# Down products of the expert stage: one plain fp32 matmul in place of three of rounded parts, on one Trainium2 core

## Chip, cores and metric

The kernel runs on one core of one Trainium2 chip. The metric is the device time of one execution in microseconds (us); lower is better.

## The reference, cut to what matters

The reference is one layer of a streaming encoder for 512 prompt frames and 32 sample frames (544 tokens, width 2048): a mixer of three branches, then PEER, an expert layer with 16384 experts of which each token takes 128 (8 heads times 16), then a last RMSNorm. The change lies in PEER's second half:

```python
u = jnp.take(u_tab, it, axis=0)
vsel = jnp.take(v_tab, it, axis=0)
a = jnp.einsum('td,tkd->tk', xt, u)
c = gt * jax.nn.gelu(a, approximate=False)
return jnp.einsum('tk,tkd->td', c, vsel)
```

All of it is float32. For the first 416 tokens (TD) the kernel doesn't gather: it computes the products with all 16384 experts densely. The gates are zero where an expert isn't chosen, so the dense coefficient `c = gate * gelu(up)` (16384 x 416) times the whole table `peer_v` (16384 x 2048) gives the same sum. The other 128 tokens are done with gathered rows.

## The kernel before, in words

All weights, the two expert tables among them, come from memory as a stream of "pieces" in the order of use, one piece being 128 x 1024 float32, 512 KB, that is eight 128 x 128 blocks. `load_piece` (L198) issues a piece's DMA from SyncE into `raw`, a ring of four (RING). `split_piece` (L213) on GpSimd makes two fp32r tensors of it: `w_hi`, the rounded piece (L218), and `w_lo`, the rest (L221), each a ring of four. `use_piece` (L234) on TensorE does three fp32r matmuls for each block and each slice of the moving operand: hi by hi (L248), hi by lo (L250), lo by hi (L252). `piece_used` counts the pieces that TensorE is done with, `split_done` those that are split. A piece's load waits until the split three places before it is done, and a split waits until the piece in its place of the fp32r rings is used.

The stages around the change are these. `stage_gates` (L2746) computes the dense gates beside the last up products. At its end VectorE multiplies the first four coefficient blocks (`weigh_first`), ScalarE rounds them (`round_first`), and VectorE takes the rests (`rest_first`).

`stage_experts` (L2906) is the down product: 32 sets G of four expert blocks (VSET), each set eight pieces and sixteen output blocks j. For each j TensorE adds up four blocks c in one of four PSUM banks (4 + j % 4), a call with a 416 column moving operand for each c, 32 x 16 x 4 = 2048 calls of the triple. VectorE adds each finished bank to `ex_y` in SBUF (L3121), which frees the bank. During set G it also makes the coefficients of set G + 1: `weigh` (L3094, gate times up), then after ScalarE's rounding (L3050) `rest` (L3099). The terms of a set, `up` and `gate`, are loaded by DMAs from ScalarE's queue (L3039, L3041), 832 KB each.

Beside this, GpSimd gathers 128 times 1 MB of `peer_v` rows for the other 128 tokens (three buffers, `Sparse.gather`, L2427). VectorE adds each, scaled, into PSUM banks 0 to 3 (`add_down`, L2450), five to a set from set 1 on. After set 26 these are turned by sixteen PE transposes (L3017). The last set is followed by the norm's sum (L3024, L3027), the reciprocal (L3145), the scaling on GpSimd and VectorE and the stores.

At the start of the stage SyncE's queue issues the four loads of `ex_y` (1088 KB each) with the loads of the next three pieces between them.

Plain fp32 matmuls stand elsewhere in the kernel before: in GLA (L1153, L1166, L1170, moving operand 512 columns), in the memory attention (L1834, 256 columns) and in the norm sums of the query heads (L2504, 272 columns; `sums`, 8 heads x 2 x 2 calls = 32 calls). GLA's L1153 is called twice in each of five blocks of four heads, 40 calls.

Of the kernel before, what the change touches and what calls it, by code (L numbers as in the profile page):

```python
# [8 lines left out]
F32 = mybir.dt.float32  # L9
F32R = mybir.dt.float32r  # L10
# [151 lines left out]
class Core:  # L162
# [72 lines left out]
    def use_piece(self, pe, slot, i, blocks, first_k=0, frees=True):  # L235

        pe.wait_ge(self.split_done, i + 1)
        for kk, (accs, his, los, first, last, *more) in enumerate(blocks, first_k):  # L240
            before, done = more or (None, None)
            if before and needed(before[1]):
                pe.wait_ge(before[0], before[1])
            at = self.halves_at(slot)
            hi = self.whi[:, at, kk * P:(kk + 1) * P]
            lo = self.wlo[:, at, kk * P:(kk + 1) * P]
            for acc, x in zip(accs, his):
                pe.matmul(acc, hi, x, start=first, stop=False)  # L248
# [2464 lines left out]
class Coefs:  # L2713


    ALL_AT, HI_AT, LO_AT = 187648, 194304, 207616

    def __init__(self, core, sparse):
        self.core, self.sparse = core, sparse
        placed = lambda name, n, at, dt: core.nc.alloc_sbuf_tensor_at(f"ex_{name}", [P, n, TD], dt, offset=at)  # L2720
        self.all = placed("c", VSET, self.ALL_AT, F32)
        self.hi, self.lo = placed("c_hi", 2 * VSET, self.HI_AT, F32R), placed("c_lo", 2 * VSET, self.LO_AT, F32R)
        self.weighed, self.hi_done, self.lo_done = [core.sem(f"ex_{n}") for n in ("weighed", "hi_done", "lo_done")]
# [9 lines left out]

    def round_first(self, act, c):
        act.wait_ge(self.weighed, c + 1)
        act.activation(self.hi[:, c, :], self.all[:, c, :], ACT.Copy).then_inc(self.hi_done, 1)

    def rest_first(self, dve, c):
        if c == 0:
            dve.wait_ge(self.sparse.dotted, SLOTS)  # L2740
        dve.wait_ge(self.hi_done, c + 1)
        dve.tensor_tensor(self.lo[:, c, :], self.all[:, c, :], self.hi[:, c, :].bitcast(F32),
                          ALU.subtract).then_inc(self.lo_done, 1)


def stage_gates(core, up, sparse, coefs, hi, lo):  # L2746
# [15 lines left out]
    with ExitStack() as ctx:  # L2762
# [21 lines left out]
        def _(pool):  # L2784
# [4 lines left out]
            for n, i in enumerate(range(AT_UP_GATES + AHEAD, AT_DOWN + AHEAD)):  # L2789
# [3 lines left out]
                core.split_piece(pool, i % RING, i, i // RING)  # L2793
# [34 lines left out]
        def _(dve):  # L2828
# [28 lines left out]
            coefs.weigh_first(dve, 0)  # L2857
            for c in range(1, VSET):
                coefs.weigh_first(dve, c)
                coefs.rest_first(dve, c - 1)  # L2860
            coefs.rest_first(dve, VSET - 1)

        @block.scalar
        def _(act):
# [16 lines left out]
            for q in range(G_TILES):  # L2881
# [3 lines left out]
                for n in range(STEPS):  # L2885
# [16 lines left out]
                    last = group == TD // GROUP - 1  # L2902
                    if last:
                        for c in range(VSET - 1):
                            coefs.round_first(act, c)
                    for p in evict_after[q][n]:  # L2906
                        if p % 2:
                            b = UP_SELECT + UP_TILE * q + p // 2
                            up.scalar(act, b // 2, b % 2)
                            if last and p == 9:  # L2910
                                coefs.round_first(act, VSET - 1)
        core.ended = {"tensor": (core.piece_used, AT_DOWN), "scalar": (up.ready, N_KEYS),
                      "vector": (coefs.lo_done, VSET)}


def stage_experts(core, sparse, coefs, up_blocks):
# [10 lines left out]
    REST_AT = {j: (c,) for c, j in enumerate((8, 9, 11, 12))}  # L2927
    FIRST_WEIGH_AT = {j: (c,) for c, j in enumerate((8, 9, 10, 11))}
    FIRST_REST_AT = {j: (c,) for c, j in enumerate((10, 11, 12, 13))}
    with ExitStack() as ctx:  # L2930
# [3 lines left out]
        c_all, c_hi, c_lo = coefs.all, coefs.hi, coefs.lo  # L2934
# [9 lines left out]
        weighed, hi_done, lo_done = coefs.weighed, coefs.hi_done, coefs.lo_done  # L2944
# [23 lines left out]
        def _(pool):  # L2968
            s = 0
            for i in range(AT_DOWN + AHEAD, N_PIECES):  # L2970
                while s < SLOTS and add_piece(s - GATHERS) + 2 <= i - AT_DOWN - RING:
                    if s == 0:
                        pool.wait_ge(*ended["tensor"])
                        pool.wait_ge(*ended["scalar"])
                        pool.wait_ge(*ended["vector"])
                        for parity in range(2):
                            pool.wait_ge(sparse.gates_stored[parity], 16 * ((G_TILES + 1 - parity) // 2))
                            pool.wait_ge(up_blocks.stored[parity], 16 * (N_KEYS // 2))
                    sparse.gather(pool, "v", buf, s, sparse.summed)
                    s += 1  # L2980
                if i == AT_DOWN + AHEAD:
                    pool.wait_ge(lo_done, VSET)
                core.split_piece(pool, i % RING, i, i // RING)
# [6 lines left out]
        def _(pe):  # L2990
            def values(G, parity):
                first = isinstance(G, int) and G <= 1
                if isinstance(G, int) and G == 1:
                    pe.wait_ge(added, KD * G - 3)
                if not first:
                    pe.wait_ge(lo_done, VSET * G + VSET)
                for piece in range(SET_PIECES):
                    blocks = []
                    for half in range(2):
                        j = 2 * piece + half  # L3000
                        free = (added, KD * G + j - 3)
                        for c in range(VSET):
                            s = VSET * parity + c
# [4 lines left out]
                    core.use_piece(pe, (AT_DOWN + piece) % RING, down_at(G) + piece, blocks)  # L3008
# [22 lines left out]
        def _(act):  # L3031
# [50 lines left out]
        def _(dve):  # L3082
# [5 lines left out]
            def weigh(G, c):  # L3088
# [22 lines left out]
            for G in range(N_SETS):  # L3111
                for j in range(KD):
# [10 lines left out]
                    if G < LAST:  # L3123
                        for c in (WEIGH_AT if G else FIRST_WEIGH_AT).get(j, ()):
                            weigh(G + 1, c)
                        for c in (REST_AT if G else FIRST_REST_AT).get(j, ()):
                            rest(G + 1, c)
# [215 lines left out]
```

## Time and profile before

| what | value |
|---|---|
| time, median of 2 runs | 4910.3 us (4909.67 to 4910.93) |
| span of the profiled execution | 4916.6 us |
| PE busy | 4838.2 us, 98% |
| DVE, POOL, ACT busy | 3264.3, 2844.3, 1497.5 us |
| granted TensorE clock, mean | 0.994 |

The profiled execution has no other time of its own than its span, which is 6.3 us above the median of the runs. PE is TensorE's matmuls, PEld its weight loads, DVE is VectorE, ACT ScalarE, POOL GpSimd, SP SyncE. The end of a matmul is modelled and reaches into the next one, so the time that a matmul costs in a dense row of them is read from starts, or from a count in a window, not from its mean duration.

### The profile page before, as it was taken

The page shows a single profiled execution, that of the slowest core. Times are in us where ns is not written, and L with a number is a line of the kernel's source. Part 1 is how long each engine was busy: PE and PEld are TensorE (multiplying, and loading weights), DVE is VectorE, ACT ScalarE, POOL GpSimd, SP SyncE. Part 2 cuts the span into 40 slices and gives each one's busy share as a digit, 9 for nine tenths or more (in the row PEclk, how much of TensorE's full clock was granted, in tenths as well). Part 3 has the DMA queues.
Part 4 walks back from the last instruction along what each step waited for, and adds up shares of the span by engine and source line. Part 5 has one row for each costly group of instructions (what it writes and reads, how often), then busy time and mean ns, then how long its engine had stood idle before and what let it go on. Part 6 is the DMA issues. An engine that isn't in the chain of part 4 may idle for free.

```text
span 4916.6 us, 78844 instructions
## 1 busy us (share of the span) xinstructions
PE 4838.2 (98%) x32224; PEld 4723.2 (96%) x32224; DVE 3264.3 (66%) x4242; ACT 1497.5 (30%) x2899; POOL 2844.3 (58%) x1650
## 2 busy tenths in 40 slices
PE   8999999999999999999999999999999999999998
PEld 8999999999998879998999999999999999999998
DVE  5877777774423534217577777666666899999855
ACT  5333333332423432102312126666662000000001
POOL 7200000003333435555277879998997999999976
PEclk9999999999999999999999999999999999999999
DMA  7334334335343536523444449999998888888852
GB/s 275 116 126 131 126 127 128 124 127 149 107 155 127 205 131 229 186 91 128 131 141 141 141 157 333 337 335 336 335 333 295 302 315 305 305 313 302 314 181 104
DMA packets 343207, 1013.06 MB, mean 206 GB/s; under 512 B 39728, under 2 KB 132112, under 8 KB 307232
## 3 DMA queue, kind: packets, MB, share of 16 engines
q1 hardware_dynamic: 165776, 526.23, 32.0%
q0 software_dynamic: 36864, 268.45, 14.5%
q10 hardware_dynamic: 140208, 213.34, 12.1%
q8 instruction: 256, 4.19, 0.3%
q14 instruction: 103, 0.84, 0.1%
HBM read 882.26 MB, written 126.76 MB: 205 GB/s over the span
## 4 chain that ended last, share of the span: by engine, by line
PE 91%; DVE 4%; DMA 2%; ACT 1%; POOL 1%; issue 1%; ACTq 0%; POOLq 0%; DVEq 0%; SPq 0%
PE ps L248 21%; PE ps L252 21%; PE ps L250 21%; PE ps L761 7%; PE ps L762 7%; PE ps L760 7%; PE ps L2821 1%; PE ps L1153 1%; PE ps L1593 1%; PE ps L1170 1%; DMA ex_gate<-gate 0%; DVE in_sums L681 0%; PE ps L1559 0%; PE ps L2516 0%; PE ps L1856 0%
## 5 line engine op out<-in xcount | busy, mean ns | idle before, releaser
L218 POOL TENSOR_SCALAR w_hi<-w_raw 128x1024 fp32r<-128x1024 f32 x678 | 788.7, 1163 | 1908.5 <-PE ps L762 1079.7
L221 POOL TENSOR_TENSOR w_lo<-w_raw,w_hi 128x1024 fp32r<-128x1024 f32 x678 | 1695.8, 2501 | 56.5
L248 PE MATMUL ps<-h_hi,w_hi 128*128 128x416 f32 (+1 forms) x3552 | 1051.1, 330 | 1.0 <-ACT later_beside L410 1.0
L252 PE MATMUL ps<-h_hi,w_lo 128*128 128x416 f32 (+1 forms) x3552 | 1034.3, 326 | 0.0
L250 PE MATMUL ps<-h_lo,w_hi 128*128 128x416 f32 (+1 forms) x3552 | 1026.4, 323 | 0.0
L248 PE MATMUL ps<-ex_c_hi,w_hi 128*128 128x416 f32 x2048 | 719.4, 351 | 4.5 <-DVE ex_y L3121 2.5
L252 PE MATMUL ps<-ex_c_hi,w_lo 128*128 128x416 f32 x2048 | 723.8, 353 | 0.0
L250 PE MATMUL ps<-ex_c_lo,w_hi 128*128 128x416 f32 x2048 | 716.2, 350 | 0.0
L248 PEld LDWEIGHTS ps<-h_hi,w_hi 128*128 128x128 f32 x3552 | 622.8, 188 | 8.9 <-issue 4.8
L250 PEld LDWEIGHTS ps<-h_lo,w_hi 128*128 128x128 f32 x3552 | 622.2, 188 | 6.2
L252 PEld LDWEIGHTS ps<-h_hi,w_lo 128*128 128x128 f32 x3552 | 619.9, 188 | 2.4
L760 PE MATMUL ps<-in_t_hi,w_hi 128*128 128x272 f32 x1472 | 423.8, 288 | 1.2 <-ACT rows_out L889 1.2
L762 PE MATMUL ps<-in_t_hi,w_lo 128*128 128x272 f32 x1472 | 424.1, 288 | 0.0
L761 PE MATMUL ps<-in_t_lo,w_hi 128*128 128x272 f32 x1472 | 423.9, 288 | 0.0
L3121 DVE TENSOR_TENSOR ex_y<-ps,ex_y 128x416 f32<-128x416 f32 x512 | 295.1, 583 | 188.1 <-PE ps L252 179.2
L2438 DVE SCALAR_TENSOR_TENSOR g_sb_u_rows<-g_sb_u_rows,ps 128x2048 f32<-128x2048 f32 x128 | 292.2, 2283 | 180.7 <-DMA g_sb_u_rows<-peer_u,sp_expert 173.0
L248 PEld LDWEIGHTS ps<-ex_c_hi,w_hi 128*128 128x128 f32 x2048 | 385.2, 188 | 8.4 <-DVE ex_y L3121 3.7
L250 PEld LDWEIGHTS ps<-ex_c_lo,w_hi 128*128 128x128 f32 x2048 | 385.7, 188 | 6.3
L252 PEld LDWEIGHTS ps<-ex_c_hi,w_lo 128*128 128x128 f32 x2048 | 385.0, 188 | 2.5
L3050 ACT ACTIVATE ex_c_hi<-ex_c 128x416 fp32r<-128x416 f32 x124 | 68.6, 553 | 1035.1 <-DVE ex_c L3094 1031.8
L740 DVE TENSOR_TENSOR w_lo<-in_sums,w_hi 128x1024 fp32r<-128x1024 f32 x184 | 225.4, 1226 | 206.9 <-ACT w_hi L718 204.5
L762 PE MATMUL ps<-h_hi,w_lo 128*128 128x272 f32 x1200 | 346.1, 288 | 0.0
(373 smaller groups left out, 9258.2 us busy)
## 6 DMA issues: line engine op xcount, KB each, us to landing
w_raw<-weights SPq DMA_DIRECT2D x906, 512.0 KB, 4.0
up<-up_out ACTq DMA_DIRECT2D x128, 208.0 KB, 6.6
gate<-g_sb_g ACTq DMA_DIRECT2D x13, 2048.0 KB, 13.4
proj<-rows_out ACTq DMA_DIRECT2D x97, 272.0 KB, 2.9
ex_up<-up ACTq DMA_DIRECT2D x16, 832.0 KB, 6.9
ex_gate<-gate ACTq DMA_DIRECT2D x16, 832.0 KB, 16.9
sp_first<-proj ACTq DMA_DIRECT2D x48, 272.0 KB, 3.6
sp_first<-up ACTq DMA_DIRECT2D x15, 832.0 KB, 7.2
```

Of the source, the lines that this page charges most:

```text
L218: pool.tensor_scalar(self.whi[:, to, :], self.raw[:, slot, :], 1.0, 1.0, ALU.mult, ALU.mult).then_inc(self.hi_done, 1)
L221: pool.tensor_tensor(self.wlo[:, to, :], self.raw[:, slot, :], self.whi[:, to, :].bitcast(F32), ALU.subtract).then_inc(self.split_done, 1)
L248: pe.matmul(acc, hi, x, start=first, stop=False)
L250: pe.matmul(acc, hi, x, start=False, stop=False)
L252: mm = pe.matmul(acc, lo, x, start=False, stop=last)
L740: dve.tensor_tensor(self.core.wlo[:, slot, :], self.source(name), self.core.whi[:, slot, :].bitcast(F32), ALU.subtract).then_inc(self.did_ ...
L760: pe.matmul(out, hi, x_hi(k), start=k == 0, stop=False)
L761: pe.matmul(out, hi, x_lo(k), start=False, stop=False)
L762: mm = pe.matmul(out, lo, x_hi(k), start=False, stop=k == PIECE_K - 1)
L2438: dve.scalar_tensor_tensor(row_of_slot, row_of_slot, 1.0, self.token_rows, ALU.mult, ALU.mult, accum_out=self.dot[:, s:s + 1]).then_inc(se ...
L3050: act.activation(c_hi[:, s, :], c_all[:, c, :], ACT.Copy).then_inc(hi_done, 1)
L3121: dve.tensor_tensor(y[:, j, 0:TD], ps[:, 4 + j % 4, 0:TD], y[:, j, 0:TD], ALU.add).then_inc(added, 1)
```

## The change

In the expert stage TensorE does one plain fp32 matmul for each block, with the loaded weights (`raw`) as they are and the unrounded coefficients. Nothing is split there: GpSimd's two operations per piece, ScalarE's rounding and VectorE's rests are gone, also those for the first set in the gates stage. The coefficients are kept in two parities of one float32 tensor. A load of a piece from AT_DOWN + 4 on waits until TensorE has used the piece that had its place. GpSimd is left with the gathers, which wait for TensorE's progress (`block_ready`) and for a free buffer.

```diff
     def load_piece(self, sp, slot, i):
 
-        if needed(i - RING + 1):
+        if i - RING >= AT_DOWN:
+            sp.wait_ge(self.piece_used, i - RING + 1)
+        elif needed(i - RING + 1):
             sp.wait_ge(self.split_done, i - RING + 1)
...
+    def use_whole_piece(self, pe, slot, i, blocks):
+
+        pe.wait_ge(self.raw_loaded[slot], 16 * (i // RING + 1))
+        for kk, (acc, x, first, last, before, done) in enumerate(blocks):
+            if before and needed(before[1]):
+                pe.wait_ge(before[0], before[1])
+            mm = pe.matmul(acc, self.raw[:, slot, kk * P:(kk + 1) * P], x, start=first, stop=last)
+            if done:
+                mm.then_inc(done, 1)
+        mm.then_inc(self.piece_used, 1)
...
-            s = 0
-            for i in range(AT_DOWN + AHEAD, N_PIECES):
-                while s < SLOTS and add_piece(s - GATHERS) + 2 <= i - AT_DOWN - RING:
...
-                core.split_piece(pool, i % RING, i, i // RING)
...
+            for s in range(SLOTS):
+                if s >= GATHERS:
+                    pool.wait_ge(block_ready, add_piece(s - GATHERS) - 1)
+                sparse.gather(pool, "v", buf, s, sparse.summed)
...
-                first = isinstance(G, int) and G <= 1
-                if isinstance(G, int) and G == 1:
+                if G:
                     pe.wait_ge(added, KD * G - 3)
-                if not first:
-                    pe.wait_ge(lo_done, VSET * G + VSET)
...
-                            blocks.append(([ps[:, 4 + j % 4, 0:TD]], [c_hi[:, s, :]], [c_lo[:, s, :]], c == 0,
-                                           c == VSET - 1, (lo_done, VSET * G + c + 1) if first and j == 0 else
+                            blocks.append((ps[:, 4 + j % 4, 0:TD], c_all[:, VSET * parity + c, :], c == 0, c == VSET - 1,
+                                           (weighed, VSET * G + c + 1) if j == 0 else
...
-                for c in range(VSET if G else 0):
-                    s = VSET * (G % 2) + c
-                    act.wait_ge(weighed, VSET * G + c + 1)
-                    if needed(G - 1):
-                        act.wait_ge(core.piece_used, down_at(G - 1))
-                    act.activation(c_hi[:, s, :], c_all[:, c, :], ACT.Copy).then_inc(hi_done, 1)
...
-                if needed(G):
-                    dve.wait_ge(lo_done, VSET * (G - 1) + c + 1)
-                dve.tensor_tensor(by_tile(c_all[:, c, :]), by_tile(up[parity][:, c, :]),
+                dve.tensor_tensor(by_tile(c_all[:, VSET * parity + c, :]), by_tile(up[parity][:, c, :]),
                                   gate[parity][:, :, c * G_TILE:(c + 1) * G_TILE], ALU.mult).then_inc(weighed, 1)
 
-            def rest(G, c):
-                dve.wait_ge(hi_done, VSET * G + c + 1)
-                dve.tensor_tensor(c_lo[:, VSET * (G % 2) + c, :], c_all[:, c, :],
-                                  c_hi[:, VSET * (G % 2) + c, :].bitcast(F32), ALU.subtract).then_inc(lo_done, 1)
```

## Rows read from the trace of the kernel before

**Rows 1.** The page: span, busy time of the engines, and the chain by engine.
```profile
span 4916.6 us, 78844 instructions
PE 4838.2 (98%) x32224; PEld 4723.2 (96%) x32224; DVE 3264.3 (66%) x4242; ACT 1497.5 (30%) x2899; POOL 2844.3 (58%) x1650
PE 91%; DVE 4%; DMA 2%; ACT 1%; POOL 1%; issue 1%; ACTq 0%; POOLq 0%; DVEq 0%; SPq 0%
```

**Rows 2.** Windows of the expert stage: PE, PEld, DVE, ACT, POOL, clock, DMA, GB/s.
```profile
4000.00:4300.00 300.00, 300.00 (x1590) 297.25 (x1589) 277.57 (x243) 18.29 (x33) 287.08 (x175) 1.00 0.86 307
4300.00:4600.00 300.00, 300.00 (x1591) 297.25 (x1590) 279.98 (x240) 17.71 (x32) 287.13 (x174) 1.00 0.86 310
```

**Rows 3.** Groups by line and shape: two of the three down matmuls (busy, mean ns, idle before).
```profile
L252 PE MATMUL ps<-ex_c_hi,w_lo 128*128 128x416 f32 x2048 | 723.8, 353 | 0.0
L248 PE MATMUL ps<-ex_c_hi,w_hi 128*128 128x416 f32 x2048 | 719.4, 351 | 4.5 <-DVE ex_y L3121 2.5 <-DVE ex_c_lo L3099 1.8
```

**Rows 4.** Timeline of PE in GLA, plain fp32 with 512 columns (start us, us).
```profile
1568.07 1.88 PE L1153 MATMUL ps<-gla_sb_v_tok,gla_sb_k_tok 128*128 128x512 f32 x4
1569.78 1.02 PE L1166 MATMUL ps<-gla_sb_v_tok,gla_sb_att 128*128 128x512 f32 x2
1570.64 1.88 PE L1170 MATMUL ps<-gla_sb_state,gla_sb_q 128*128 128x512 f32 x4
...
1583.52 1.88 PE L1170 MATMUL ps<-gla_sb_state_in,gla_sb_q_sample 128*128 128x512 f32 x4
```

**Rows 5.** Window of that stretch: PE, clock, DMA share, GB/s.
```profile
1568.07:1583.52 15.45, 15.45 (x39) 1.00 0.05 18
```

**Rows 6.** Timeline of PE in the memory attention: plain fp32 with 256 columns.
```profile
1370.96 1.03 PE L1834 MATMUL ps<-ma_sb_k,ma_sb_q 128*128 128x256 f32 x4
```

**Rows 7.** Tile ma_sb_k: min/median/max ns, first and last start.
```profile
L1834 PE MATMUL ps<-ma_sb_k,ma_sb_q x64: 377/379/382, 1371.0 to 1489.7; 128*128 128x256 f32 x64
```

**Rows 8.** Groups by line and shape: plain fp32 matmuls, 40 and 32 calls.
```profile
L1153 PE MATMUL ps<-gla_sb_v_tok,gla_sb_k_tok 128*128 128x512 f32 x80 | 37.8, 595 | 0.0
L2504 PE MATMUL ps<-sel_sb_sq,const_sb 128*128 128x272 f32 x64 | 16.1, 394 | 0.0
```

**Rows 9.** First and last start of a down matmul (tile ex_c_hi; min/median/max ns).
```profile
L248 PE MATMUL ps<-ex_c_hi,w_hi x2048: 347/352/548, 3721.5 to 4892.1; 128*128 128x416 f32 x187
```

**Rows 10.** Windows at the start of the expert stage, columns as in Rows 2.
```profile
3740.00:3750.00 10.00, 10.00 (x55) 9.92 (x54) 0.95 (x2) 0.00 (x0) 8.16 (x6) 1.00 1.06 382
3750.00:3760.00 10.00, 8.02 (x33) 7.11 (x32) 8.82 (x8) 1.65 (x3) 9.65 (x6) 0.83 1.07 380
3760.00:3780.00 20.00, 17.48 (x81) 16.14 (x81) 15.29 (x19) 1.70 (x4) 14.37 (x10) 0.91 0.79 279
```

**Rows 11.** The chain of waits at the start of the stage (start us, us).
```profile
3729.81 21.35 DMA ex_gate<-gate
```

**Rows 12.** Loads of weight pieces in the expert stage, issue to landing.
```profile
DMA to landing us min/median/max: 3.1/4.9/17.3
```

**Rows 13.** DMA issues of the expert stage: the gathers, median us to landing.
```profile
ex_v_rows<-peer_v,sp_expert POOLq DMA_INDIRECT x128, 8.4
```

**Rows 14.** Groups of the expert stage, 3720 to 4893: other engines.
```profile
L221 POOL TENSOR_TENSOR w_lo<-w_raw,w_hi 128x1024 fp32r<-128x1024 f32 x254 | 627.6, 2471 | 21.2
L2450 DVE SCALAR_TENSOR_TENSOR ps<-ex_v_rows,sp_dot,ps 128x2048 f32<-128x2048 f32 x127 | 297.5, 2343 | 6.4 <-DMA ex_v_rows<-peer_v,sp_expert 6.2
L3121 DVE TENSOR_TENSOR ex_y<-ps,ex_y 128x416 f32<-128x416 f32 x512 | 295.1, 583 | 188.1 <-PE ps L252 179.2 <-DMA ex_y<-x 8.4
L218 POOL TENSOR_SCALAR w_hi<-w_raw 128x1024 fp32r<-128x1024 f32 x253 | 291.7, 1153 | 58.0 <-PE ps L252 47.5 <-DMA w_raw<-weights 6.2 <-issue 0.5
L3099 DVE TENSOR_TENSOR ex_c_lo<-ex_c,ex_c_hi 128x416 fp32r<-128x416 f32 x124 | 193.1, 1557 | 0.0
L3094 DVE TENSOR_TENSOR ex_c<-ex_up,ex_gate 128x416 f32<-128x416 f32 x64 | 114.6, 1790 | 8.6 <-DMA ex_gate<-gate 8.6
```

**Rows 15.** The chain behind the last down matmul.
```profile
4893.34 0.72 DVE ex_squares L3108
```

More of the change, by code:

```diff
@@ L2713 @@
 class Coefs:
-    ALL_AT, HI_AT, LO_AT = 187648, 194304, 207616
+    AT = 194304
     def __init__(self, core, sparse):
         self.core, self.sparse = core, sparse
[L2720 to L2723, printed above, removed]
+        self.all = core.nc.alloc_sbuf_tensor_at("ex_c", [P, 2 * VSET, TD], F32, offset=self.AT)
+        self.weighed = core.sem("ex_weighed")
     def weigh_first(self, dve, c):
@@ L2732, in weigh_first @@
                           self.sparse.first_gate[:, :, c * G_TILE:(c + 1) * G_TILE], ALU.mult).then_inc(self.weighed, 1)
[L2734 to L2743, printed above, removed]
 def stage_gates(core, up, sparse, coefs, hi, lo):
@@ L2792, in _ @@
                     s += 1
-                core.split_piece(pool, i % RING, i, i // RING)
+                if i < AT_DOWN:
+                    core.split_piece(pool, i % RING, i, i // RING)
             while s < SLOTS:
@@ L2856, in _ @@
                 s += 1
-            coefs.weigh_first(dve, 0)
-            for c in range(1, VSET):
+            for c in range(VSET):
                 coefs.weigh_first(dve, c)
-                coefs.rest_first(dve, c - 1)
-            coefs.rest_first(dve, VSET - 1)
         @block.scalar
@@ L2901, in _ @@
                                        g[:, parity, 0:VSET, :], ACT.Copy).then_inc(sparse.first_gate_copied, 1)
[L2902 to L2905, printed above, removed]
                     for p in evict_after[q][n]:
@@ L2909, in _ @@
                             up.scalar(act, b // 2, b % 2)
-                            if last and p == 9:
-                                coefs.round_first(act, VSET - 1)
         core.ended = {"tensor": (core.piece_used, AT_DOWN), "scalar": (up.ready, N_KEYS),
-                      "vector": (coefs.lo_done, VSET)}
+                      "vector": (coefs.weighed, VSET)}
 def stage_experts(core, sparse, coefs, up_blocks):
@@ L2926, in stage_experts @@
     WEIGH_AT = {j: (c,) for c, j in enumerate((0, 2, 4, 6))}
-    REST_AT = {j: (c,) for c, j in enumerate((8, 9, 11, 12))}
     FIRST_WEIGH_AT = {j: (c,) for c, j in enumerate((8, 9, 10, 11))}
-    FIRST_REST_AT = {j: (c,) for c, j in enumerate((10, 11, 12, 13))}
     with ExitStack() as ctx:
@@ L2933, in stage_experts @@
         gate = [sparse.first_gate, sb("gate", [P, G_TILES, VSET * G_TILE])]
-        c_all, c_hi, c_lo = coefs.all, coefs.hi, coefs.lo
+        c_all = coefs.all
         y = sb("y", [P, KD, T])
@@ L2943, in stage_experts @@
         terms_loaded = [sem(f"terms_loaded{s}") for s in range(2)]
-        weighed, hi_done, lo_done = coefs.weighed, coefs.hi_done, coefs.lo_done
+        weighed = coefs.weighed
         block_ready, added = sem("block_ready"), sem("added")
@@ L2968, in _ @@
         def _(pool):
-            s = 0
-            for i in range(AT_DOWN + AHEAD, N_PIECES):
-                while s < SLOTS and add_piece(s - GATHERS) + 2 <= i - AT_DOWN - RING:
[L2972 to L2983, printed above, removed]
+            pool.wait_ge(*ended["tensor"])
+            pool.wait_ge(*ended["scalar"])
+            pool.wait_ge(*ended["vector"])
+            for parity in range(2):
+                pool.wait_ge(sparse.gates_stored[parity], 16 * ((G_TILES + 1 - parity) // 2))
+                pool.wait_ge(up_blocks.stored[parity], 16 * (N_KEYS // 2))
+            for s in range(SLOTS):
+                if s >= GATHERS:
+                    pool.wait_ge(block_ready, add_piece(s - GATHERS) - 1)
+                sparse.gather(pool, "v", buf, s, sparse.summed)
             pool.wait_ge(copied_by_act, 1 + POOL_SCALED)
@@ L3002, in values @@
                         for c in range(VSET):
-                            s = VSET * parity + c
-                            blocks.append(([ps[:, 4 + j % 4, 0:TD]], [c_hi[:, s, :]], [c_lo[:, s, :]], c == 0,
-                                           c == VSET - 1, (lo_done, VSET * G + c + 1) if first and j == 0 else
+                            blocks.append((ps[:, 4 + j % 4, 0:TD], c_all[:, VSET * parity + c, :], c == 0, c == VSET - 1,
+                                           (weighed, VSET * G + c + 1) if j == 0 else
                                            None if c else ended["scalar"] if G == 0 and j == 2 else free,
                                            block_ready if c == VSET - 1 and half == 0 else None))
-                    core.use_piece(pe, (AT_DOWN + piece) % RING, down_at(G) + piece, blocks)
+                    core.use_whole_piece(pe, (AT_DOWN + piece) % RING, down_at(G) + piece, blocks)
             def both(q):
@@ L3125, in _ @@
                             weigh(G + 1, c)
-                        for c in (REST_AT if G else FIRST_REST_AT).get(j, ()):
-                            rest(G + 1, c)
                     elif j >= 2:
```

## The prediction

> **What bounds the kernel now.** I read the page first. TensorE is busy for 98% of the span and makes 91% of the chain that ended last; VectorE is at 66%, GpSimd at 58% [rows 1]. Such means hide stages, so the next view is the windows of the expert stage, where the whole change lies. In two stretches of 300 us TensorE is busy for all of it, at the full clock (1.00, the 2.4 GHz level), and begins 1590 + 1591 matmuls [rows 2]. One matmul of the triple thus costs 600 / 3181 = 188.6 ns, start to start, and one call of three 565.9 ns. The mean durations of 351 to 353 ns in the groups [rows 3] are not that price, since each end reaches into the next matmul. The same groups show 4.5 us of idle before the first of the triples and none before the last [rows 3]: TensorE waits for nobody. But two others are close behind: GpSimd is busy for 287 of 300 us and VectorE for 278 to 280, the DMA engines at 0.86 [rows 2]. So the stage is bound by TensorE, with the splitting on GpSimd hidden just below it.
>
> **What the change does to TensorE.** The 2048 triples go: 2048 x 3 x 188.6 = 1159 us (with the unrounded quotient). In their place stand 2048 calls of a plain fp32 matmul with 416 columns. The first question is how many instructions such a call is. L1153 has 40 calls and 80 matmuls in the trace, L2504 has 32 calls and 64 [rows 8], so a call is two instructions, each with its own weight load, and the change adds 4096 matmuls for 6144.
>
> The second question is the time of one. No plain fp32 matmul of 416 columns stands in the trace, but there are dense rows of them with more and with fewer columns. In GLA, from 1568.07 to 1583.52 us, 36 matmuls of 512 columns start (4 + 2, then three times 4 + 4 + 2, of which the first rows and the end stand in the group) [rows 4], at the full clock [rows 5]: 15.45 / 36 = 429.2 ns each. That is 1024 columns' time at 2.4 GHz (426.7 ns) and 2.5 ns: two cycles a column. With 256 columns, four of them take 1.03 us from the first start to the last end [rows 6]. With the 0.379 us that the last of them has by itself [rows 7], three steps are left of 217 ns each. Between 217.0 at 256 and 429.2 at 512 lies 349.6 at 416; scaled down from 512 by 2 / 2.4 ns a column it is 349.2. I take 349.1, and the call costs 698.2 ns against 565.9: 1.23 times as much. Four passes of a column's time replace three passes that are each 15.3 ns longer than 416 columns at 2.4 GHz (173.3 ns). Added: 4096 x 349.1 = 1430 us. **Net: +271 us**, all of it on the path that sets the end, since TensorE idles nowhere in the stage.
>
> The bounds of the price: the low one is 217 ns, the nearest row below, as if 160 columns more were free (889 us, net -270); the high one is 429.2, the row above (1758 us, net +599). The two rows are so well in line with their column counts that I keep 346.7 (832 columns' time alone) to 352 for the likeliest case, -10 to +12 us.
>
> The Trainium skill bears on this in "TensorE: Matmul & The Clock Gate", section "Wait — 56ns, not 53.3ns?": a warm matmul costs its N columns at 2.4 GHz and about 2.5 ns. By that rule the triple would cost 3 x 175.8 ns, the stage before 1080 us, and the change +350 us. This case's windows disagree for the fp32r matmuls (188.6, not 175.8) [rows 2] and agree for the plain ones if a column counts double (429.2) [rows 4]. The measured rows decide.
>
> **The start of the stage.** From the first down matmul at 3721.5 to the end of the last's own time at 4892.6 (the last L248 starts at 4892.1, two more follow) [rows 9] are 1171.1 us. Of these 1159 are matmuls, 1.7 are the sixteen transposes, and some 10.5 remain. They lie between 3750 and 3780: 33 + 81 matmuls where 159 would fit, with a granted clock of 0.83 and 0.91 [rows 10], the engine having paused before it. The cause stands in the chain: the gate terms of set 1 take 21.35 us to land, until 3751.2 [rows 11]; VectorE waits 8.6 us for them [rows 14] while banks stay full, then does its products and rests in a row. With the change set 0 takes 44.7 us instead of 36.2 (64 x 698.2 ns), and the first wait for a bank that hangs on these terms, that of output block 13, comes at 3721.5 + 13 x 2.79 = 3757.8 instead of 3751. The rests between are gone too. Against it, the gathers now start as soon as the last stage's stores have landed, which is when the terms' load starts (3729.8) [rows 11], 3 MB at once, beside the terms, the four `ex_y` loads and the pieces, in a stretch where the DMA engines were at 1.06 and 382 GB/s already [rows 10]. Before, they stood on GpSimd behind the splits of nine pieces. And the loads of `ex_y` 1 to 3 now stand on SyncE's queue behind loads that wait for pieces 0, 1 and 2 to be used, 5.6 us apart; output blocks 4, 8 and 12 need them 11.2 us apart, so they are in time. Bounds: the terms land at 3751 as before (nothing lost, 10.5 us gained), or some 10 us later (all of it kept). I take 3.5 us left: **-7 us**.
>
> **Does the stream of weights keep up.** A piece is freed only when TensorE has used it; three others, 3 x 5.59 = 16.8 us, then cover its load. A landing takes 4.9 us in the median, 17.3 at most [rows 12], and the worst are those at the start. Per set 8 pieces, 1.7 MB of terms and five gathers are 11.1 MB, in 44.7 us 249 GB/s against 307 now [rows 2]. So no steady wait; if every load of a piece were as late as the worst, 0.5 us a piece, 126 us, is the upper bound, and I take 0. A gather takes 8.4 us [rows 13] and its slot comes round every three output blocks, 8.4 us, with three buffers: hidden.
>
> **What goes on the other engines.** GpSimd loses 253 splits of 1.15 + 2.47 us, 919 us in all, VectorE 193 us of rests, ScalarE its roundings [rows 14]. All of it lay beside the busy TensorE, so it is worth nothing here. VectorE has for a set 16 x 0.58 + 5 x 2.34 + at most 4 x 1.79 = 28 us of work in 44.7 [rows 14]. In the gates stage the four roundings and rests lie beside up products; the first down matmul follows the last up product without a gap today, so nothing is gained there: 0. After the last down matmul the chain is a sum of squares, the norm and the scaling, from 4893.34 [rows 15] to the end at 4916.6; GpSimd has been free before, and this stays at 24 us: 0.
>
> **The sum.** +271 - 7 = +264 us. The profiled span of 4916.6 would become 5181. Its 6.3 us above the median of the runs I take as the same after: 4910.3 + 264 = **5174 us**.
>
> **Rivals.**
> (a) The extra 15.3 ns of an fp32r matmul belong not to its format but to the change of weights under a loaded memory (DMA share 0.86). Then plain ones would pay them too: 4096 x 362 = 1483 us, +324 - 7, so 5227 us. For it: the rows of GLA stand where the DMA share is 0.05 [rows 5]. Against it: they load new weights for every matmul as well, and the two pay 2.5 ns. Chance 0.08.
> (b) The start goes worse: gathers, terms and pieces collide, sets 0 and 1 run dry in two or three places, 10 to 25 us beyond the forecast: about 5192. For it the 1.06 of the windows [rows 10], against it the slower draw of everything else. Chance 0.09.
> (c) The other side, one mechanism: the plain matmul with weights straight from `raw` takes one cycle a column in this shape, so two instructions at 188.6 ns. Then 2048 x 2 x 188.6 = 773 us of matmuls; the point from which the change is no loss is 283 ns an instruction. The DMA engines would bind then: a set of 24.1 us wants 11.1 MB, at the 382 GB/s seen at most in these windows 29 us for the 26 sets with gathers and 24.1 for six, 899 us in all: -272 us, about 4640. For it speaks only that no matmul of this very shape is in the trace; both plain rows speak against. Chance 0.02.
> (d) The change doesn't do what it says, in that something still sets a longer step: a wait that empties TensorE once a set long enough for the lower clock level. Four calls at half the clock in each of 32 sets cost 32 x 4 x 0.7 = 89 us: 5263 us. For it: the new wait for the banks at a set's head (`added`); against it: the same wait, on VectorE that has more air. Chance 0.03.
>
> **How the numbers follow.** The forecast has 0.78, with a range of its own of 5160 to 5190: 346.7 to 352 ns an instruction, a start that keeps none or all of its 10.5 us. The range takes in (b) as well and is 5158 to 5205; (a), (c) and (d) lie outside with 0.13. A measurement of this kernel tells 2% (98 us) from no change; faster by more has 0.02, within it 0.01 (half-way prices), slower 0.97.
>
> **What would show it.** Right: a down group of 4096 plain matmuls, a window in mid-stage with 2.86 starts a us and the clock at 1.00; from first to last down matmul 1435 us; GpSimd busy only with gathers; DMA share near 0.70. The start: fewer than 5 us of idle of TensorE, the gate terms landing by 3757. Wrong: 2048 matmuls instead of 4096, a step of 362 or of 189 ns, idle of TensorE put down to weight loads, or an idle at each set's head.

## The result, and the profile after

The kernel after takes 5178.9 us (median of 2 runs, 5178.73 to 5179.15) against 4910.3: +268.6 us, a ratio of 1.0546 with a 95% interval of 1.0515 to 1.0576. Forecast were 5174 us. A second measurement, 4 runs of the same kernel beside 13 of the kernel before on the same chip, gave 5174.8 against 4914.0 us: +260.8 us, a ratio of 1.0539 (1.0522 to 1.0557).

The page of the kernel after, its span, busy times and the share of the chain by engine, answering to [rows 1]:

```profile
span 5176.7 us, 73697 instructions
PE 5100.9 (99%) x30176; PEld 4346.8 (84%) x30176; DVE 2953.6 (57%) x4114; ACT 1426.6 (28%) x2771; POOL 1898.6 (37%) x1138
PE 93%; DVE 3%; DMA 2%; POOL 1%; ACT 1%; issue 1%; ACTq 0%; POOLq 0%; DVEq 0%; SPq 0%
```

TensorE has 2048 matmuls fewer (30176 against 32224) and is busy 263 us longer. GpSimd lost 946 us of work, VectorE 311, and nothing of that shows in the time. The windows in mid-stage, in the columns of [rows 2]:

```profile
4000.00:4300.00 300.00, 300.00 (x860) 163.21 (x859) 151.47 (x168) 0.00 (x0) 31.71 (x33) 1.00 0.73 253
4300.00:4600.00 300.00, 300.00 (x861) 163.23 (x860) 149.67 (x168) 0.00 (x0) 32.77 (x34) 1.00 0.72 249
4600.00:4900.00 300.00, 300.00 (x861) 163.28 (x860) 151.16 (x168) 0.00 (x0) 30.65 (x32) 1.00 0.70 243
```

TensorE is busy throughout, at the same clock, with little more than half the matmuls of [rows 2]. The counts are not quite starts: a window also counts a matmul that began before it and still runs at its edge. The price of one is therefore read from a row without a pause. The timeline of the kernel after has one that takes in all of mid-stage, up to the transposes (start us, us):

```profile
3756.99 1170.67 PE L266 MATMUL ps<-ex_c,w_raw 128*128 128x416 f32 x3352 [0.77 <-DVE ex_y L3090]
```

Less the 0.51 us of its last matmul, 3351 steps take 1170.2 us: 349.2 ns each. In the kernel before, five sets follow the transposes, 320 triples. From the second matmul of the first triple to that of the last are 957 steps:

```profile
4711.48 0.35 PE L250 MATMUL ps<-ex_c_lo,w_hi 128*128 128x416 f32 x1
4892.26 0.35 PE L250 MATMUL ps<-ex_c_lo,w_hi 128*128 128x416 f32 x1
```

That is 188.9 ns each, where the prediction has 188.6 from the counts of [rows 2]. The share of the DMA engines fell from 0.86 to between 0.70 and 0.73. The group of the down matmul in the page, with its idle time, answers to [rows 3]:

```profile
L266 PE MATMUL ps<-ex_c,w_raw 128*128 128x416 f32 x4096 | 1430.8, 512 | 0.8 <-DVE ex_y L3090 0.8
```

There are 4096 of them for 2048 calls. The mean of 512 ns is again a modelled end and not the price. Their first and last start, and the operation on VectorE that makes the coefficients, from the view of the tile `ex_c` of the kernel after (durations are minimum, median, maximum in ns), against [rows 9] and the last line of [rows 14]:

```profile
L266 PE MATMUL ps<-ex_c,w_raw x4096: 512/512/617, 3719.7 to 5152.4; 128*128 128x416 f32 x196
L3067 DVE TENSOR_TENSOR ex_c<-ex_up,ex_gate x64: 579/582/594, 3755.8 to 5083.6; 128x416 f32<-128x416 f32 x64
```

The stage, from the first start to the last plus 0.35 us (one step), is 1433.0 us against 1171.1: +261.9. Its head lies 1.8 us earlier, and from the last matmul to the end are 24.0 us in both. So the profiled spans differ by 260.1 us, all of it made in the stage. The medians of two runs each differ by 268.6. Single executions scatter: in the profiled executions here the first down matmul starts anywhere from 3714.1 to 3726.8 us, and the unchanged kernel after alone has 3719.7 in one and 3714.1 in another, with a stage of 1433.0 and 1433.6 us. The +260.8 of the larger second measurement is close to the +261.9 of the stage.

The chain of waits at the start of the stage (start us, us), against [rows 11]:

```profile
3726.42 29.40 DMA ex_gate<-gate
3755.89 0.46 issue
3756.35 0.60 DVE ex_y L3090
3756.99 43.22 PE ps L266 x123
```

The gate terms of set 1 take 8 us longer from issue to landing than before (29.4 against 21.35), at 3755.8, and still cost TensorE 0.8 us only. And the weight pieces in the stage, issue to landing, against [rows 12]:

```profile
DMA to landing us min/median/max: 3.0/4.1/12.1
```

No piece is later than the 16.8 us that three others cover.

### The profile page after: what moved, and what is told of

The parts are those of the page before. It is cut to its first block, busy times and chain, and to the rows that moved or that the text cites. A ratio compares the mean times of both kernels' runs of the same rounds, so it can differ in the third digit from the quotient of the medians.

```text
span 5176.7 us, 73697 instructions
## 1 busy us (share of the span) xinstructions
PE 5100.9 (99%) x30176; PEld 4346.8 (84%) x30176; DVE 2953.6 (57%) x4114; ACT 1426.6 (28%) x2771; POOL 1898.6 (37%) x1138
## 4 chain that ended last, share of the span: by engine, by line
PE 93%; DVE 3%; DMA 2%; POOL 1%; ACT 1%; issue 1%; ACTq 0%; POOLq 0%; DVEq 0%; SPq 0%
PE ps L266 27%; PE ps L250 13%; PE ps L254 13%; PE ps L252 13%; PE ps L774 7%; PE ps L775 7%; PE ps L773 7%; PE ps L2822 1%; PE ps L1166 1%; PE ps L1606 1%; DMA ex_gate<-gate 1%; PE ps L1183 1%; DVE in_sums L694 0%; PE ps L1572 0%; POOL w_lo L223 0%
## 5 line engine op out<-in xcount | busy, mean ns | idle before, releaser
L266 PE MATMUL ps<-ex_c,w_raw 128*128 128x416 f32 x4096 | 1430.8, 512 | 0.8 <-DVE ex_y L3090 0.8
L266 PEld LDWEIGHTS ps<-ex_c,w_raw 128*128 128x128 f32 x4096 | 778.1, 190 | 652.4 <-issue 651.0
L220 POOL TENSOR_SCALAR w_hi<-w_raw 128x1024 fp32r<-128x1024 f32 x422 | 494.3, 1171 | 1840.6 <-PE ps L775 1079.7
L223 POOL TENSOR_TENSOR w_lo<-w_raw,w_hi 128x1024 fp32r<-128x1024 f32 x422 | 1063.3, 2520 | 35.2
L2440 POOL DMA_INDIRECT ex_v_rows<-peer_v,sp_expert x128 | 123.1, 961 | 1055.0 <-DVE ps L2463 947.9
L774 PE MATMUL ps<-h_lo,w_hi 128*128 128x272 f32 x1200 | 346.0, 288 | 0.0
L773 PE MATMUL ps<-h_hi,w_hi 128*128 128x272 f32 x1200 | 345.5, 288 | 0.0
L2463 DVE SCALAR_TENSOR_TENSOR ps<-ex_v_rows,sp_dot,ps 128x2048 f32<-128x2048 f32 x127 | 298.1, 2347 | 0.0
```

The source lines that it names most:

```text
L220: pool.tensor_scalar(self.whi[:, to, :], self.raw[:, slot, :], 1.0, 1.0, ALU.mult, ALU.mult).then_inc(self.hi_done, 1)
L223: pool.tensor_tensor(self.wlo[:, to, :], self.raw[:, slot, :], self.whi[:, to, :].bitcast(F32), ALU.subtract).then_inc(self.split_done, 1)
L266: mm = pe.matmul(acc, self.raw[:, slot, kk * P:(kk + 1) * P], x, start=first, stop=last)
L773: pe.matmul(out, hi, x_hi(k), start=k == 0, stop=False)
L774: pe.matmul(out, hi, x_lo(k), start=False, stop=False)
L2463: dve.scalar_tensor_tensor(self.token_rows, buf[:, s % GATHERS, :], c, self.token_rows, ALU.mult, ALU.add).then_inc(self.summed, 1)
```

## Experiments: is it the format of the matmul, or what was built around it

**The triple in the new stage.** Everything as after, but three fp32r matmuls for each block, on the fp32r tensors left over from the last up product. The down product's weights are therefore not the right ones; only its time is of use. The tensor of the coefficients is declared fp32r, which the cut leaves out.

```diff
-            mm = pe.matmul(acc, self.raw[:, slot, kk * P:(kk + 1) * P], x, start=first, stop=last)
+            ws = (self.whi, self.whi, self.wlo)
+            for n, w in enumerate(ws):
+                mm = pe.matmul(acc, w[:, slot, kk * P:(kk + 1) * P], x, start=first and n == 0, stop=last and n == len(ws) - 1)
```

Expected:

> The kernel after, with three fp32r matmuls for each block again, on the fp32r tensors left over from the last up product (so the down product's weights are not the right ones), and nothing split in the stage. Everything else (ring of four, waits for used pieces, gathers) is as after. Theory 1, the price of the plain format is the whole loss: 6144 matmuls at 188.6 ns, 3.18 us for six... in a mid-stage window of 300 us 1590 starts, and the time falls back to 4902 us (4895 to 4912), the start of the stage giving a few us less than before. Theory 2, the new waits and the ring of four that is freed only by TensorE cost part of it: the time stays above 4950 us and TensorE idles for weights in mid-stage.

Measured: 4916.9 us (10 runs), ratio to before 1.0008 (0.9998 to 1.0017). Its windows, columns as above:

```profile
3750.00:3760.00 10.00, 6.52 (x34) 5.76 (x32) 0.59 (x1) 0.00 (x0) 0.00 (x0) 1.00 1.06 388
3760.00:3780.00 20.00, 14.25 (x61) 13.91 (x62) 7.16 (x14) 0.00 (x0) 0.00 (x0) 0.74 0.82 261
4000.00:4300.00 300.00, 300.00 (x1590) 297.62 (x1589) 185.10 (x210) 0.00 (x0) 40.17 (x42) 1.00 0.85 305
```

The count of mid-stage is that of [rows 2] again and with it the whole time, so the four-deep ring, the waits for used pieces and the new order of the gathers cost nothing in mid-stage. One thing was off: I expected 4902 us, with a better start than before. The start is worse: the stage takes 1174.6 us (3726.8 to 4901.4) against 1171.1, the clock falls to 0.74 as shown above, and the group of the hi products has 9.2 us of idle time against the 4.5 of [rows 3]:

```profile
L268 PE MATMUL ps<-ex_c,w_hi 128*128 128x416 f32 x4096 | 1104.7, 351 | 9.2 <-DVE ex_y L3092 7.2 <-DMA w_raw<-weights 2.0
```

A set takes 36.3 us again while the first three gathers go out at once. The plain kernel, with 44.7 us a set, has 0.8 us of this idle; the next run, with 37.9 us a set, shows that the length of the set makes the difference.

**Fewer columns.** The kernel after with 352 moving columns; the last 64 dense tokens get no new down product.

```diff
-                            blocks.append((ps[:, 4 + j % 4, 0:TD], c_all[:, VSET * parity + c, :], c == 0, c == VSET - 1,
+                            blocks.append((ps[:, 4 + j % 4, 0:352], c_all[:, VSET * parity + c, 0:352], c == 0, c == VSET - 1,
```

Expected:

> The kernel after with 352 instead of 416 moving columns in the plain matmul (the last 64 of the dense tokens get no new down product). Theory 1, two cycles a column and 2 ns: 4096 matmuls at 295 ns, 219 us less than after, 4960 us. Rival, a cost of the instruction that is not in its columns (weight load or the read of the raw piece): the step stays at 349 ns and the time at 5179 us; half-way would be some 5070.

Measured: 4964.4 us (4 runs), ratio to before 1.0109 (1.0092 to 1.0126). The mid-stage window:

```profile
4000.00:4300.00 300.00, 300.00 (x1015) 192.66 (x1014) 177.33 (x199) 0.00 (x0) 37.17 (x39) 1.00 0.82 297
```

The price of one again from a row without a pause, that after the transposes, 639 steps and a last matmul of 0.46 us:

```profile
4747.61 189.50 PE L266 MATMUL ps<-ex_c,w_raw 128*128 128x352 f32 x640
```

295.8 ns a matmul, 53.3 less for 64 columns less: 0.83 ns a column, two cycles at 2.4 GHz. With that the price of the plain matmul is its columns and 2.5 ns. The time is 4 us above the 4960 expected. The sets are shorter, and the start suffers as in the run before: TensorE waits 6.7 us for a bank, and between 3750 and 3760 us the granted clock is 0.67.

**And the triple with fewer columns.** The first experiment with 384 columns; the last 32 dense tokens get no new down product. The edit is the one above with 384.

Expected:

> The first run of the unsplit triple with 384 instead of 416 moving columns (the last 32 dense tokens get no new down product). What are the 15.3 ns that an fp32r matmul takes beyond its columns? Theory A, a cost added to each matmul: the step falls by 32 columns' time, 13.3 ns, to 175.3 ns, and the time by 82 us to 4835 us. Theory B, a floor from its weight load, which the trace shows as 188 ns long: the step stays at 188.6 ns and the time at 4917 us.

Measured: 4837.0 us (4 runs). In the window of mid-stage:

```profile
4000.00:4300.00 300.00, 300.00 (x1710) 300.00 (x1710) 197.25 (x223) 0.00 (x0) 42.99 (x45) 1.00 0.90 330
```

From the first to the last lo product after the transposes are 957 steps again:

```profile
4643.33 0.34 PE L268 MATMUL ps<-ex_c,w_lo 128*128 128x384 f32 x1
4811.34 0.33 PE L268 MATMUL ps<-ex_c,w_lo 128*128 128x384 f32 x1
```

175.6 ns a matmul, 13.3 less for 32 columns less: one cycle a column, and 15.6 ns stay. Between 384 and 416 columns they are added to each fp32r matmul and are no floor of 188 ns. What they are is not shown by this; that the plain format doesn't pay them is (349.2 ns is 832 columns' time and 2.5 ns). Nor do they hang on the load of the memory: the 188.9 ns of the kernel before were read where the DMA engines are at 0.35, and the 4923 matmuls counted from 3780.0 to 4709.4 us, where they are at 0.85, give the same once the one or two running at the edge are taken off.

## Experiments: what the other engines' work is worth

**Splitting kept beside the plain matmul.** The kernel after, with GpSimd doing for each piece two operations of the old size again, on tensors that nobody reads. The gathers stand between them in GpSimd's queue, so the first three are issued at 3735, 3745 and 3751 us and not at 3727 to 3729.

```diff
+            for i in range(AT_DOWN, N_PIECES):
...
+                pool.wait_ge(block_ready, i - AT_DOWN + 1)
+                pool.tensor_scalar(core.whi[:, to, :], core.wlo[:, to, :].bitcast(F32), 1.0, 1.0, ALU.mult,
+                                   ALU.mult).then_inc(core.hi_done, 1)
+                pool.wait_ge(core.hi_done, i + 1)
+                pool.tensor_tensor(core.wlo[:, to, :], core.wlo[:, (to + 1) % RING, :].bitcast(F32),
+                                   core.whi[:, to, :].bitcast(F32), ALU.subtract).then_inc(core.split_done, 1)
```

Expected:

> The kernel after, with GpSimd doing two operations of 128 x 1024 for each piece again (on the fp32r rings that nobody reads now, so the result is the same). Theory 1, the removed splitting lay beside TensorE and was worth nothing: 5179 us (5171 to 5187), though VectorE's coefficient products go back from 582 ns to about 1.8 us and GpSimd is busy for over 200 of 300 us. Rival, the quiet GpSimd hides part of the price of the plain matmul (SBUF traffic, a VectorE that is late with a bank): over 5195 us.

Measured: 5174.4 us (4 runs), ratio to before 1.0530 (1.0514 to 1.0546), the kernel after to within its interval. Its window and its coefficient products:

```profile
4000.00:4300.00 300.00, 300.00 (x860) 163.21 (x859) 155.66 (x167) 0.00 (x0) 222.78 (x142) 1.00 0.73 253
```
```profile
L3077 DVE TENSOR_TENSOR ex_c<-ex_up,ex_gate x64: 576/862/2237, 3753.4 to 5084.6; 128x416 f32<-128x416 f32 x64
```

GpSimd is busy for 223 of 300 us again and the time doesn't move: the splitting lay beside TensorE. TensorE has no idle time at all in the down group here, as in the run with the gathers held back, below, which fits their later issue. My 1.8 us for the coefficient products was too much. They run at 0.86 us in the median and up to 2.4 (2.2 in the group shown), against a median of 0.58 in all runs where GpSimd only gathers and 1.79 in the mean before [rows 14].

**GpSimd relieved in the kernel before.** All three products are kept; ScalarE rounds the pieces from the twelfth on, up to the last five.

```diff
+            def round_piece(i):
+                slot, to = i % RING, core.halves_at(i % RING)
+                if i == ACT_FROM:
+                    act.wait_ge(core.split_done, i)
+                act.wait_ge(core.piece_used, i - RING + 1)
+                act.wait_ge(core.raw_loaded[slot], 16 * (i // RING + 1))
+                act.activation(core.whi[:, to, :], core.raw[:, slot, :], ACT.Copy).then_inc(core.hi_done, 1)
```

Expected:

> The kernel before with all three products and ScalarE rounding the pieces from the twelfth on. Theory, TensorE binds and GpSimd, though at 287 of 300 us, costs nothing: 4912 us (4905 to 4918), GpSimd down to some 240 of 300 us. Rival, GpSimd at 0.96 delays a piece now and then: 10 us or more less than before.

Measured: 4909.8 us (10 runs), ratio 0.9992 (0.9982 to 1.0001). In its window GpSimd falls to 205 of 300 us (I had said some 240) and VectorE from 278 to 230, and TensorE's row is the same:

```profile
4000.00:4300.00 300.00, 300.00 (x1590) 297.30 (x1589) 230.29 (x240) 84.16 (x98) 204.85 (x109) 1.00 0.86 311
```

**Two products for three.** The kernel before, in which the down stage leaves out the product of the rounded weights with the rests of the coefficients. This asks how far below TensorE the splitting lay.

```diff
-            for acc, x in zip(accs, los):
-                pe.matmul(acc, hi, x, start=False, stop=False)
+            if i < AT_DOWN:
+                for acc, x in zip(accs, los):
+                    pe.matmul(acc, hi, x, start=False, stop=False)
```

Expected:

> The kernel before, in which the down stage leaves out the product of the rounded weights with the rests of the coefficients: two fp32r matmuls for three, the splitting kept. TensorE alone needs 4096 x 188.6 = 773 us. Theory 1: GpSimd, hidden just below TensorE before, takes over: 3.62 us a piece for the two operations and 5/8 of a gather of 1.28 us, 26 sets at 35.4 us and 6 at 29.0, 1094 us, so about 4833 us. Rival: the DMA engines bind instead, 847 us of stage and 4590 us. If nothing takes over: 4524 us.

Measured: 4864.7 us (4 runs), ratio 0.9904 (0.9887 to 0.9920): 48 us for a third of the matmuls, whose 2048 x 188.9 ns are 387. Two windows, the first with gathers, the second after their end:

```profile
4000.00:4300.00 300.00, 229.76 (x1063) 207.76 (x1063) 267.15 (x244) 18.05 (x33) 286.95 (x176) 0.94 0.87 311
...
4700.00:4800.00 100.00, 86.05 (x420) 76.40 (x419) 69.72 (x83) 8.19 (x15) 97.75 (x54) 1.00 0.52 172
```

The matmuls come in bursts here, so the length of a set is read from the loads of the gate terms, one a set:

```profile
4026.85 0.53 ACTq L3042 DMA_DIRECT2D ex_gate<-gate  x1
4672.99 0.53 ACTq L3042 DMA_DIRECT2D ex_gate<-gate  x1
```

Eighteen sets with gathers take 35.9 us each, where the set before took 36.3 (192 x 188.9 ns). Without gathers a set takes some 30.5 (128 matmuls at the rate of the second window). GpSimd's 287 of 300 us is thus its full load, gaps of the queue included. The waits put GpSimd first too (who waited for whom, us, times, longest); behind it TensorE waits 77.6 us for banks and 54.6 for the rests of coefficients, both VectorE's:

```profile
PEld ps L248 <- POOL w_lo L221: 146.4, 127, 3.0
DVE ps L2451 <- DMA ex_v_rows<-peer_v,sp_expert: 104.4, 61, 7.0
PE ps L248 <- POOL w_lo L221: 102.5, 121, 2.6
```

I had expected 4833 us from GpSimd's durations alone, 35.4 us for 26 sets and 29.0 for six. The 0.5 and 1.5 us that a set really took more are some 22 of the 32 us missed; a slower start is in the rest (the window from 3740 to 3750 us counts 8 matmuls, at a clock of 0.50). In the kernel before, TensorE and GpSimd were within 0.4 us of each other in a set.

**Two products, and ScalarE rounds.** Both edits together.

Expected:

> The run with two products (the product of the rounded weights with the rests of the coefficients left out), in which ScalarE, busy for 18 of 300 us before, makes the rounded pieces from the twelfth on, so that GpSimd has only the rests (2.47 us) and the gathers: 3.3 us a piece instead of 4.5. Theory 1, GpSimd bound the two products and VectorE comes next: 16 adds of 0.58, five of 2.34 and eight operations of 1.6 to 1.8 us a set are 34 us, 26 sets of 34 and 6 of 22.5, 1020 us of stage, 4760 us (4700 to 4790). Theory 2, the DMA engines come next: 4626 us as in the run with one product. If GpSimd wasn't the bound: 4865 us as before.

Measured: 4711.3 us (4 runs), ratio 0.9587 (0.9572 to 0.9602). The window:

```profile
4000.00:4300.00 300.00, 262.23 (x1259) 241.20 (x1260) 300.00 (x286) 104.78 (x119) 243.45 (x127) 0.95 0.97 363
```

VectorE is busy for all 300 us, and TensorE waits 111.6 us in the stage for it to free banks, so it is the next in line, as forecast. The DMA engines are close behind, at 0.97. But a set takes 30.7 us by the loads of its terms and not 34. The coefficient operations took 1.39 and 1.58 us in the mean and not 1.6 to 1.8, and operations of VectorE overlap: the busy times of its groups in this window add up to 319.8 us of 300. This kernel is faster than both, though it leaves a product out of the down stage and so doesn't compute as finely as they do. With all three products none of the runs comes below the kernel before by more than its interval.

**One product.** The new stage with one fp32r matmul for each block on the left-over tensors (weights not the right ones, two products left out).

Expected:

> As the run before, with one fp32r matmul for each block in place of three (two products of the three are left out, and the weights are not the right ones). TensorE alone would need 2048 x 188.6 = 386 us. Theory 1: the DMA engines then bind at some 382 GB/s, a set of 11.1 MB in 29 us for 26 sets and 5.9 MB in 15.5 for six, about 847 us of stage and 4590 us of time. Rival: the gathers and VectorE's adds (five of 2.34 us and sixteen of 0.58 a set, 21 us with nothing else in the way) let the stage run in 26 x 23 + 6 x 13 = 676 us, 4415 us. If neither binds: 4130 us.

Measured: 4625.8 us (2 runs), ratio 0.9418 (0.9399 to 0.9437). Its window:

```profile
4000.00:4300.00 300.00, 175.83 (x642) 142.70 (x641) 217.74 (x253) 0.00 (x0) 47.76 (x50) 0.79 1.00 377
```

The DMA engines are at 1.00 and 377 GB/s: that is where this stage ends however cheap the products are. By the loads of its terms a set with gathers takes 29.8 us and not the 29.0 of theory 1, which makes some 20 of the 36 us above its 4590. The order of the bounds with 416 dense tokens is TensorE, GpSimd, VectorE, DMA, at 4910, 4865, 4711 and 4626 us; the last of these runs has no splitting and no rests of coefficients either.

## Experiments: the start of the stage

**Gathers held back in the kernel after.**

```diff
                 if s >= GATHERS:
                     pool.wait_ge(block_ready, add_piece(s - GATHERS) - 1)
+                else:
+                    pool.wait_ge(block_ready, 6 + s // 2)
```

Expected:

> The kernel after, with the first three gathers held back until pieces 5 and 6 of set 0 are under way. Theory, these 3 MB made the gate terms of set 1 land after 29.4 us instead of 21.35: the terms land within 22 to 25 us of their issue, the one idle of TensorE at 3756 us goes, and the time falls by 0 to 1 us, too little for the clock on the wall. Rival, the terms were late for their own 512 byte packets: 29 us as before.

Measured: 5175.7 us (4 runs), ratio 1.0534 (1.0517 to 1.0552), beside 1.0539 of the unchanged kernel after on the same chip. Its tile view gives the first coefficient product of set 1:

```profile
L3069 DVE TENSOR_TENSOR ex_c<-ex_up,ex_gate x64: 580/582/584, 3742.6 to 5079.6; 128x416 f32<-128x416 f32 x64
```

It starts 25.9 us after the first matmul (3716.7), the moment output block 8 is added, where in the kernel after it starts 36.1 us behind it and waits for the terms. The view of the DMA queues shows the landing itself (KB, us from issue to landing):

```profile
ex_gate<-gate ACTq DMA_DIRECT2D x1, 832.0 KB, 17.4
```

So the three gathers did hold the terms up, by 12 us, more than the 4 to 7 that I had expected, and the 0.8 us of idle is gone. The time doesn't show it, as expected. The unchanged kernel, for the record:

> The kernel after, unchanged, beside the next one on the same chip: 5179 us (5172 to 5186), ratio 1.053 to 1.055.

It measured 5174.8 us (4 runs).

**ex_y spread in the kernel before.** The opposite question: does the new order of the `ex_y` loads, by itself, mend the old start?

```diff
             for n in range(4):
+                if n:
+                    sp.wait_ge(core.piece_used, AT_DOWN + n)
                 sp.dma_start(y[:, 4 * n:4 * n + 4, :], rows("x2")[:, 4 * n:4 * n + 4, :]).then_inc(y_loaded[n], 16)
```

Expected:

> The kernel before, with the loads 1 to 3 of ex_y held back until pieces 0, 1 and 2 of the down product are used, as they are in the kernel after. Theory, they delay the gate terms of set 1: the terms land by 3745 us instead of 3751, TensorE's idle of 4.5 us and its clock dip at 3753 to 3771 go, 8 us less, ratio 0.998. Rival, the total of bytes up to then binds and not their order: no difference within 3 us.

Measured: 4913.2 us (11 runs), ratio 0.9998 (0.9989 to 1.0007). The chain:

```profile
3724.67 22.48 DMA ex_gate<-gate
```

The terms take 22.48 us from their issue, not less than the 21.35 before. They land at 3747.2, but the stage begins earlier in this execution: behind its first down matmul that is 30.9 us, against 29.7 before, where the theory wanted 23.5. TensorE's idle before the hi products is 6.8 us in this profile. My theory fell: the order of these loads moves nothing. That the bytes up to then bind, with the DMA engines at over 1.0, fits this and the gathers held back, whose 3 MB do move the terms; it is not shown by itself.

## Why the prediction was right

- **A call is two instructions**: 4096 matmuls for 2048 calls, as read from L1153 and L2504 [rows 8].
- **The price of one**: 349.1 ns forecast from the GLA and the memory attention rows [rows 4, 6], 349.2 measured. The interpolation between two lengths carried over to a third, in a stage with fifteen times GLA's DMA share. 4096 x 349.2 = 1430 us, as forecast.
- **The price before**: here the prediction misread a little. It took the window counts 1590 and 1591 [rows 2] for starts; they hold the matmuls running at the edges too. From starts the step is 188.9 ns, the triples are 1160.6 us and not 1159, and the rest that the old start holds is 8.8 us and not 10.5. **The net** is then +269.6, where +271 was forecast. That it is all on the path is shown by the triple in the new stage: with the old format back, the time is within 0.2% of before.
- **The start**: 3.5 us left forecast, 7 gained. Measured: 1433.0 - 1430.2 - 1.7 = about 1 us left, of which the wait for a bank is 0.8, so some 7.7 gained. It came about as told: the wait hangs on the terms at output block 13, and they are nearly in time. That the gathers delay the terms was an argument then and is shown now.
- **The stream of weights**: 0 forecast, none measured; the latest piece took 12.1 us where I had allowed 17.3.
- **Other engines**: 0 forecast, 0 measured, from both sides (splitting kept, 1.0530; splitting lightened in the kernel before, 0.9992).
- **Sum**: +269.6 - 7.7 = +261.9 in the stage, +264 forecast; +260.8 between the medians of the larger measurement, +268.6 between those of two runs, whose interval reaches from 253 to 283 us.

Two small things in the prediction don't hold. It carried over 6.3 us between span and median, but a run's time lies some 2 us above its own span (5178.73 and 5176.7), and the 6.3 only compared different executions; as it was taken off on both sides, it did no harm. And its own bounds add up to 5193 us at the upper end, not 5190.

Of the rivals, (a) wanted a step of 362 ns; it is 349.2 in the row that takes in mid-stage, where the DMA share is 0.70 to 0.73. (b) and (d) wanted idle of TensorE in the first sets or at each set's head; there is 0.8 us in all. (c) wanted half the step. Its second half, that the DMA engines would bind a fast stage at some 382 GB/s, was borne out by the run with one product (377 GB/s, 4626 us against the 4640 of the rival), though not in this kernel.

What was luck: the start rests on a near miss. With the same order of loads TensorE's idle at the start is 0.8 us at 44.7 us a set, 6.7 at 37.9 (352 columns), 9.2 at 36.3 (the triple) and 10.1 at 33.7 (the triple with 384 columns), where the kernel before, with its own order, has 4.5 at 36.3.

## What to carry to other kernels

Price a matmul of a new format from starts in a dense row of the same format elsewhere in the trace, not from the count of a window, which takes in those running at its edges. Count instructions per call before multiplying: one plain fp32 call was two instructions of two cycles a column, and four passes are dearer than three, even when the three pay 13 ns more each. Work taken off an engine that is 96% busy is still worth nothing while another has no idle time; what it is worth shows only when the first bound is lowered, and then only down to the next (48 of 387 us here). When an edit slows the bound, expect its queues and waits to look harmless: the same order of loads did harm as soon as the sets were short.

## What the runs showed of the hardware that was not expected

- An fp32r matmul costs one cycle a column and 15.6 ns at the two lengths tried in this stage (188.9 ns at 416 columns, 175.6 at 384). That is no constant of the format: in the kernel before, from 499.68 to 699.54 us, 1593 steps of 272 columns take 125.5 ns each, the columns and 12.1 ns (L760 to L762, another helper of the kernel; why they take less is open). A plain one costs two cycles a column and 2.5 ns (349.2 at 416, 295.8 at 352, 429.2 at 512).
- A VectorE product of two SBUF tensors, 128 x 416, took 582 ns in the median in the kernel after (579 to 594) and 1.79 us in the mean before, where GpSimd splits pieces all the time. With as many GpSimd operations per piece but a set of 44.7 us it was 0.86 in the median and 2.4 at most. It isn't GpSimd's busy share alone: at 223 of 300 us the product took those 0.86, at 205 of 300, in the kernel before with GpSimd relieved, 1.28 in the median. VectorE's adds that read PSUM took 583 and 591 ns in the kernels before and after. So GpSimd's splitting goes with the longer product of two SBUF tensors; by which path it stretches it is open.
